# The long convolution of a hybrid decoder: four shifted copies in the rows, four weight blocks in the array's quarters

**Profile.** How to read it: one execution, slowest core, us unless ns; L and a number is a source line. 1 busy time by engine, 2 the same in 40 slices (tenths; PEclk the granted TensorE clock), 3 DMA queues, 4 the chain that set the end, 5 groups by cost and what they waited for, 6 DMA issues and landing times.

```text
span 2432.1 us, 33710 instructions; the slowest of 8 cores (2414.9 to 2432.1 us)
## 1 busy us (share of the span) xinstructions
PE 2163.7 (89%) x11964; PEld 1024.1 (42%) x12192; DVE 1231.4 (51%) x1279; ACT 1240.4 (51%) x1697; POOL 465.4 (19%) x540
## 2 busy tenths in 40 slices
PE   4989887978999999899997998889889999998895
PEld 1434444443434444344443454444433444443342
DVE  3453443354338870898054534343436497349823
ACT  1335887755465631545232578785456555243421
POOL 1100000010104440444010100001200244124420
PEclk9989999989999999999998999999999999999998
DMA  9645111663424553556465631054622455435633
GB/s 206 128 83 129 40 40 46 164 85 50 63 37 70 79 83 60 88 100 118 68 129 121 133 93 40 14 159 65 103 35 39 70 74 88 73 60 101 111 56 98
DMA packets 139810, 206.83 MB, mean 85 GB/s; under 512 B 56192, under 2 KB 70784, under 8 KB 139648
## 3 DMA queue, kind: packets, MB, share of 16 engines
q0 software_dynamic: 72160, 122.52, 34.7%
q1 hardware_dynamic: 67488, 82.14, 11.0%
HBM read 295.63 MB, written 23.07 MB: 131 GB/s over the span
## 4 chain that ended last, share of the span: by engine, by line
PE 60%; DVE 12%; issue 11%; ACT 10%; DMA 4%; SPq 3%; POOL 0%; DVEq 0%; ACTq 0%; POOLq 0%
PE psum L335 26%; PE psum L1220 12%; PE psum L324 7%; SPq L588 2%; PE psum L725 2%; PE psum L663 2%; DVE UU L1272 2%; DVE GT L1272 2%; PE psum L692 2%; DMA WS<-w_up 2%; PE psum L207 2%; PE psum L428 1%; PE psum L660 1%; ACT PP L761 1%; DVE XA L307 1%
## 5 line engine op out<-in xcount | busy, mean ns | idle before, releaser
L335 PE MATMUL psum<-HB,WS 128*128 128x512 bf16 x1631 | 365.6, 381 | 30.0 <-DVE UU L1269 21.9
L335 PE MATMUL psum<-HA,WS 128*128 128x512 bf16 x1632 | 360.7, 379 | 13.2 <-DMA WS<-w_up 6.8
L1220 PE MATMUL psum<-G,WD 128*128 128x512 bf16 x1380 | 307.0, 379 | 1.5
L374 ACT ACTIVATE SQY<-psum 128x1024 bf16<-128x1024 f32 x96 | 98.3, 1024 | 369.1 <-PE psum L1220 251.1
L1313 POOL TENSOR_TENSOR G<-GT,UU 128x1024 bf16<-128x1024 f32 x88 | 220.7, 2508 | 206.9 <-ACT GT L1245 94.1
L335 PEld LDWEIGHTS psum<-HB,WS 128*128 128x128 bf16 x1664 | 162.2, 98 | 230.3 <-issue 39.8
L335 PEld LDWEIGHTS psum<-HA,WS 128*128 128x128 bf16 x1664 | 161.8, 98 | 207.0 <-issue 13.8
L1220 PEld LDWEIGHTS psum<-G,WD 128*128 128x128 bf16 x1408 | 137.7, 98 | 166.2
L1235 ACT ACTIVATE GT<-psum,PAR 128x1024 f32<-128x1024 f32 x88 | 106.3, 1208 | 117.8 <-PE psum L335 75.3
L537 DVE TENSOR_TENSOR RT<-psum,CSN 128x512 f32<-128x512 f32 x128 | 80.9, 682 | 162.5 <-PE psum L324 161.5
L1272 DVE SCALAR_TENSOR_TENSOR GT<-psum,PAR,GT 128x1023 f32<-128x1023 f32 x88 | 112.7, 1281 | 96.4 <-ACT GT L1235 90.5
(11 more groups left out here) (151 smaller groups left out, 3144.5 us busy)
## 6 DMA issues: line engine op xcount, KB each, us to landing
WS<-w_up POOLq DMA_DIRECT2D x176, 256.0 KB, 3.9
WD<-w_dn POOLq DMA_DIRECT2D x64, 352.0 KB, 4.4
VR<-vd SPq DMA_DIRECT2D x24, 768.0 KB, 4.9
WS<-w_in POOLq DMA_DIRECT2D x64, 256.0 KB, 5.5
XA<-xT SPq DMA_DIRECT2D x16, 512.0 KB, 11.2
XB<-xT SPq DMA_DIRECT2D x16, 512.0 KB, 15.0
WS<-w_out POOLq DMA_DIRECT2D x32, 256.0 KB, 4.0
WS<-w_mkv POOLq DMA_DIRECT2D x32, 256.0 KB, 5.2
```

The costliest lines, as they stand in the source:

```text
L335: mm = pe.matmul(ps[b + tq], WS[:, s, kc, :], rhs(kc, tq), start=kc == 0, stop=kc == 7)
L374: act.activation(out=SQY[:, slot, :], in_=pair(bk.bank(tile)), func=AF.Square).then_inc(*bk.hit("sq", ("sq", nm, oc)))
L1220: mm = pe.matmul(ps[b + tq], WD[:, n % 3, i, :], G[:, gc, tbs(tq)], start=gc == 0, stop=gc == NGC - 1)
```

**Timings so far.**

| What | Value |
|---|---|
| profiled execution, its own time | 2433.7 us |
| its span (slowest core, core 0) | 2432.1 us |
| PE busy | 2163.7 us (89%) |
| DVE busy | 1231.4 us (51%) |
| ACT busy | 1240.4 us (51%) |
| POOL busy | 465.4 us (19%) |
| granted TensorE clock, core 0 | 0.969 |
| convolution matmuls, line 725 | x459 recorded, 124.3 us busy |
| `VR<-vd` loads on SP's queue | x24, 768.0 KB each, 4.9 us from issue to landing (median) |
| mixing stage of the two layers | about 209 to 412 us and 1395 to 1600 us of the span |

**Task.**

```python
D_MODEL, BATCH, SEQ, DEPTH = 1024, 8, 2048, 2
CONV_CH, CONV_KERNEL = 256, 31
DILATED_PATTERNS = ((128, 1), (512, 4), (2048, 16))
...
def causal_dwconv(x, w, b):
    k = w.shape[0]
    y = lax.conv_general_dilated(x, w[:, None, :], window_strides=(1,), padding=((k - 1, 0),),
                                 dimension_numbers=('NWC', 'WIO', 'NWC'),
                                 feature_group_count=x.shape[-1])
    return y + b

def conformer_conv_mixer(a_val, a_gate, w, b, ln_g, ln_b):
    u = a_val * jax.nn.sigmoid(a_gate)
    u = causal_dwconv(u, w, b)
    u = layer_norm(u, ln_g, ln_b)
    return jax.nn.silu(u)
```

**Patch.** The 31 taps are padded to 32. Tap `4 * part + i` of 32 channels becomes a block of 32 rows in a 128x32 weight matrix, so that one matmul applies four taps to 32 channels; four of them, for the four groups of 32 channels, write the four quarters of the output's partitions. There are 32 matmuls of 128x32 weights for a tile instead of 31 of 128x128, each still over 512 tokens. Their input `X4` holds 32 channels four times, shifted by a token each; SP makes it from `UPB` with 16 transfers within SBUF for each of the eight tiles of a layer, into a ring of three. DVE builds the weights (`TAPS`) in two operations a layer; the 62 activations of `act_diag` are gone. The loads of `VR` stand on the same queue, in a fixed order with the new transfers.

```diff
-            if h:
-                act_diag(act, l, i)
...
-    def act_diag(act, l, part):
-
-        if part == 0:
-            for w in bk.due("act", ("ident", l), ("par",), ("h", l, "mix_pre", 7, 1), *stored(l, 1)):
-                act.wait_ge(*w)
-        for n in range(8 * part, min(8 * part + 8, 62)):
-            ins = act.activation(out=DGS[:, n // 31, n % 31, :], in_=IDENT, func=AF.Identity, scale=par(l, "conv_w", n))
-            if n % 31 == 30:
-                ins.then_inc(*bk.hit("diag", ("diag", l, n // 31)))
...
+        if h:
+            dve_taps(dve, l)
...
+    def dve_taps(dve, l):
+
+        for w in bk.due("dve", ("ident", l), ("par",), ("h", l, "mix_pre", 7, 1), *stored(l, 1)):
+            dve.wait_ge(*w)
+        for ch in range(2):
+            c0 = PC["conv_w"] + 32 * ch
+            taps = PAR[:, l, c0:c0 + 32].unsqueeze(2).to_broadcast([128, 32, 32])
+            eye = EYE.unsqueeze(1).to_broadcast([128, 32, 32])
+            dve.tensor_tensor(out=TAPS[ch].rearrange("p c a j -> p (c a) j"), in0=eye, in1=taps, op=ALU.mult).then_inc(
+                *bk.hit("diag", ("diag", l, ch)))
...
     def pe_conv(pe, l, tb, ch, part):
 
         tile = ("conv", l, ch, tb)
+        n = 2 * tb + ch
         if part == 0:
             b, emptied = bk.open_tile(tile, at=6 + ch)
-            for w in bk.due("pe", *emptied, ("diag", l, ch), ("upad", l), ("glu", l, ch, tb)):
+            for w in bk.due("pe", *emptied, ("diag", l, ch), ("x4", l, n)):
                 pe.wait_ge(*w)
-        for j in range(4 * part, min(4 * part + 4, 31)):
-            mm = pe.matmul(ps[6 + ch], DGS[:, ch, j, :], UPB[:, ch, 2 + j + tb * TB:2 + j + (tb + 1) * TB], start=j == 0, stop=j == 30)
+        for c in range(4):
+            mm = pe.matmul(ps[6 + ch][32 * c:32 * c + 32, :], TAPS[ch][:, c, part, :], X4[:, n % 3, c, 4 * part:4 * part + TB],
+                           start=part == 0, stop=part == 7)
         if part == 7:
             mm.then_inc(*bk.hit("full", ("full", tile)))
...
     def sp_mix(sp, l):
 
-        for n in range(12):
-            p, pat = n // 3, (2, 0, 1)[n % 3]
-            slot, prev = bk.take("vr", 5, (p, pat)) if l == 0 else (bk.slot("vr", (p, pat)), [((n - 5) // 3, (2, 0, 1)[(n - 5) % 3])] if n >= 5 else [])
-            before = [("v_used", l, *key) for key in prev]
-            if n == 0:
-                before += [("v_out", l, blk) for blk in range(14, 16)] + [("full", ("a_val", l, 1, 1))]
-            if n == 2:
-                before += [("full", ("a_val", l, 1, 3))]
-            for w in bk.due("sp", *before):
-                sp.wait_ge(*w)
...
-            dst = VR[:, slot, :, :]
-            sp.dma_start(out=dst.rearrange("p (m r) c -> p m r c", m=4) if pat == 1 else dst, in_=src).then_inc(
-                *bk.hit("vr%d" % slot, ("v_in", l, p, pat), by=16))
+        for what, n in ([("x4", n) for n in range(3)] + [("v", n) for n in range(5)] + [("x4", 3), ("x4", 4), ("v", 5), ("v", 6), ("v", 7),
+                        ("x4", 5), ("x4", 6), ("v", 8), ("v", 9), ("v", 10), ("x4", 7), ("v", 11)]):
+            (sp_values if what == "v" else sp_taps)(sp, l, n)
...
+    def sp_taps(sp, l, n):
+
+        tb, ch = n // 2, n % 2
+        before = [("full", ("conv", l, ch_, tb_)) for tb_, ch_ in [((n - 3) // 2, (n - 3) % 2)] if n >= 3]
+        for w in bk.due("sp", ("upad", l), *[("glu", l, ch, i) for i in range(4)], ("h", l, "mix_pre", 7, 1), *stored(l, 1), *before):
+            sp.wait_ge(*w)
+        for c in range(4):
+            for i in range(4):
+                at = 2 + i + TB * tb
+                sp.dma_start(out=X4[32 * i:32 * i + 32, n % 3, c, :], in_=UPB[32 * c:32 * c + 32, ch, at:at + TB + 28]).then_inc(
+                    *bk.hit("xf%d" % (n % 3), ("x4", l, n), by=16))
...
+    def sp_values(sp, l, n):
+
+        p, pat = n // 3, (2, 0, 1)[n % 3]
+        slot, prev = bk.take("vr", 5, (p, pat)) if l == 0 else (bk.slot("vr", (p, pat)), [((n - 5) // 3, (2, 0, 1)[(n - 5) % 3])] if n >= 5 else [])
+        before = [("v_used", l, *key) for key in prev]
+        if n == 0:
+            before += [("v_out", l, blk) for blk in range(14, 16)] + [("full", ("a_val", l, 1, 1))]
+        if n == 2:
+            before += [("full", ("a_val", l, 1, 3))]
...
-    put("DGS", [128, 2, 31, 128], BF16, o)
-    put("VR", [128, 5, 16, 192], BF16, ha)
+    o = put("X4", [128, 3, 4, TB + 28], BF16, o)
+    put("TAPS0", [128, 4, 8, 32], BF16, o)
+    t["TAPS"] = [t["TAPS0"], t["TAPS1"]]
+    o = put("VR", [128, 5, 16, 192], BF16, ha)
+    put("UB", [128, HT], BF16, o)
...
-    cw = f(inp["conv_w"]).reshape(NL, 31, 2, 128).transpose(0, 3, 2, 1).reshape(NL, 128, 62)
-    par[:, :, PC["conv_w"]:PC["conv_w"] + 62] = cw
+    cw = np.zeros((NL, 32, 256), np.float32)
+    cw[:, 0:31] = f(inp["conv_w"])
+    cw = cw.reshape(NL, 8, 4, 8, 32).transpose(0, 2, 4, 3, 1).reshape(NL, 128, 64)
+    par[:, :, PC["conv_w"]:PC["conv_w"] + 64] = cw
```

More of the change, by code:

```diff
@@ L26 @@
 for _n, _w in [("g_mix_pre", 8), ("g_mix_post", 8), ("g_mem_pre", 8), ("g_mem_kv", 8), ("g_mem_post", 8),
-               ("g_ffn_pre", 8), ("g_ffn_post", 8), ("conv_w", 62), ("conv_b", 2), ("conv_ln_g", 2),
+               ("g_ffn_pre", 8), ("g_ffn_post", 8), ("conv_w", 64), ("conv_b", 2), ("conv_ln_g", 2),
                ("conv_ln_b", 2), ("lru_conv_w", 8), ("lru_conv_b", 2), ("lru_b_a", 2), ("lru_b_i", 2),
@@ L31 @@
     _o += _w
-NPAR = _o
+NPAR = -(-_o // 8) * 8
 W_IN_EXT = 2560
 SEMAPHORES = ["setup_sp", "setup_pool", "masks", "xin0", "xin1", "xin2", "xin3", "xin4", "sqv", "xst0", "xst1", "xre0", "xre1", "consts", "full", "sq", "rs", "h", "x",
-              "y", "ynorm", "ws0", "ws1", "ws2", "ws3", "wv", "gw", "csn0", "csn1", "ones_v", "rope", "rot", "mv0", "mv1", "mv2", "mv3", "vs", "vd0", "vd1",
+              "y", "ynorm", "ws0", "ws1", "ws2", "ws3", "wv", "gw", "csn0", "csn1", "ones_v", "rope", "rot", "mv0", "mv1", "mv2", "mv3", "xf0", "xf1", "xf2", "vs", "vd0", "vd1",
               "vr0", "vr1", "vr2", "vr3", "vr4", "pexp", "o_out", "rinv", "attn", "diag", "glu_s", "glu", "conv", "ln", "silu",
@@ L172, in program @@
         sb[n] for n in ("WV", "VS", "GW", "CSN", "RT", "QT", "KT", "VR", "PP", "P2", "OS", "R2", "CA"))
-    UPB, STG, DGS, SGT, AC, BG, BX, UB, U, T1, T2, T3 = (sb[n] for n in ("UPB", "STG", "DGS", "SGT", "AC", "BG", "BX", "UB", "U", "T1", "T2", "T3"))
+    UPB, STG, X4, TAPS, EYE, SGT, AC, BG, BX, UB, U, T1, T2, T3 = (sb[n] for n in ("UPB", "STG", "X4", "TAPS", "EYE", "SGT", "AC", "BG", "BX", "UB", "U", "T1", "T2", "T3"))
     SQ = SQY.rearrange("p a t -> p (a t)").rearrange("p (a t) -> p a t", a=4)
@@ L508, in dve_project @@
                 dve.wait_ge(*w)
+            dve.memset(UPB[:, :, 32 + S:], 0.0)
             dve.memset(UPB[:, :, 0:32], 0.0).then_inc(*bk.hit("glu", ("upad", l)))
@@ L552, in pool_project @@
             *bk.hit("wv", ("wv", l), by=16))
-        pool.dma_start(out=IDENT, in_=dr["ident"]).then_inc(*bk.hit("setup_pool", ("ident", l), by=16))
+        pool.dma_start(out=IDENT, in_=dr["ident"][:, 0:128]).then_inc(*bk.hit("setup_pool", ("ident", l), by=16))
+        pool.dma_start(out=EYE, in_=dr["ident"][:, 128:160]).then_inc(*bk.hit("setup_pool", ("ident", l), by=16))
         for a in range(4):
@@ L1012, in sp_mix @@
             sp.dma_start(out=MT[:, c, :], in_=dr["memT"][c * 128:(c + 1) * 128, :]).then_inc(*bk.hit("memx", ("memx", l), by=16))
+    def sp_taps(sp, l, n):
[16 more added lines that the diff above has]
+            before += [("full", ("a_val", l, 1, 3))]
+        for w in bk.due("sp", *before):
+            sp.wait_ge(*w)
+        src = dr["vd"][p]
+        if pat == 0:
+            src = src.rearrange("(j k) c -> k j c", k=128)
+        elif pat == 1:
+            src = src.rearrange("(m k r) c -> k m r c", m=4, k=128)
+        else:
+            src = src.rearrange("(k r) c -> k r c", k=128)
+        dst = VR[:, slot, :, :]
+        sp.dma_start(out=dst.rearrange("p (m r) c -> p m r c", m=4) if pat == 1 else dst, in_=src).then_inc(
+            *bk.hit("vr%d" % slot, ("v_in", l, p, pat), by=16))
     def CROSS(h):
@@ L1494, in sbuf_map @@
     o = put("MEAN", [128, 128], BF16, o)
-    o = put("CST", [128, 32], F32, o)
+    o = put("CST", [128, 24], F32, o)
     o = put("SQY", [128, 2, HT], BF16, o)
@@ L1501, in sbuf_map @@
     z = o
-    o = put("UPB", [128, 2, 32 + S], BF16, xa)
+    o = put("UPB", [128, 2, 40 + S], BF16, xa)
     o = put("BX", [128, 2, 4 + S], F32, o)
@@ L1506, in sbuf_map @@
     o = put("AC0", [128, 2, TB], F32, o)
-    put("UB", [128, HT], BF16, o)
+    put("TAPS1", [128, 4, 8, 32], BF16, o)
     t["STG"] = []
@@ L1532, in sbuf_map @@
     o = put("AC1", [128, 2, TB], F32, o)
+    put("EYE", [128, 32], BF16, o)
     t["AC"] = [t["AC0"], t["AC1"]]
@@ L1561, in build_once @@
                         ("w_dn", [NL, 8, 128, NGC, 128]), ("cos", [128, S]), ("sin", [128, S]), ("msk", [128, 2 * TB]),
-                        ("ident", [128, 128])):
```

(3 more changed lines are left out.)

**Outcome.** Change in run time: +1.0%.

The changed kernel took 2454.99 and 2460.18 us, the kernel before 2431.85 to 2436.39 us; the ratio is 1.0101, with a 95% interval of 1.0078 to 1.0125.

The account below looks back on a forecast made before the run. PE and ACT were taken to limit the mixing stage in turn; each layer loses 17 to 22 us at its start and gets 15 to 25 back, nearly nothing on balance: 2437 us, range 2400 to 2480.

Parts of the forecast that it names:

- The quarters side by side: Convolution in the mixing stage: an eighth of a tile, four matmuls, falls from 1.04 to 0.3 to 0.5 us.
- PE time freed, 35 to 45 us a layer: Mixing stage: convolution quarters running side by side free 35 to 45 us of PE a layer.
- The 15 to 25 us a layer that this would bring: Mixing stage: only 15 to 25 us a layer counted as gained, since ACT's 150 us stay, unevenly loaded.
- The stall of 17 to 22 us a layer: Mixing stage's start: new transfers on SP's queue delay the VR loads, so each layer loses 17 to 22 us.
- The 62 activations worth nothing: The 62 activations that vanish lie where PE is the limit, so removing them gains nothing.
- The way it would end slower, no overlap of the quarters, at about 2490 us: Mixing-stage convolution: 256 matmuls cost PE what 248 did, the stall stays, about 2490 us; chance of over 2% slower 0.16.

**Why the prediction was right or wrong.**

**What the measured outcome comes from.** The change makes the kernel 1.01% slower because 48 small transfers stand on SP's queue ahead of the first load of the attention's values (the loads of `VR`). They hold the queue for 31.31 us in each layer, and PE stands still until the loads behind them land. Cut the mixing stage in two: its start, from PE's first score matmul to its first values matmul on the second load (pattern 0), and its rest, from there to the output projection. The start grew from 14.3 to 34.9 us a layer, and the rest gained 7.8 us. With the first three loads moved ahead of the second and third tile of `X4`, and nothing else altered, the kernel took 2425.73 us against 2432.9 for the kernel before, ratio 0.9958. With 4 transfers a tile instead of 16, the same bytes and order, it took 2416.95 us against 2432.17, ratio 0.9936; that kernel leaves out the spreading of the channel groups over the rows that the convolution needs.

**The quarters side by side: right.** It was expected that an eighth of a tile would fall from 1.04 to 0.3 to 0.5 us on PE; it fell from 0.87 to 0.33 us, start to next start (the 1.04 holds the latency of the last matmul). The Trainium skill, "TensorEngine Tiling (Array Packing)", section "Theoretical Speedup", gives up to four times for a dimension of at most 32; the trace has 2.6 times, between matmuls of other array shapes.

**PE time freed, 35 to 45 us a layer: right for the convolution's own rows, not for PE as a whole.** In the changed kernel's trace the convolution holds 24.94 us of PE in the rest of the first stage; with whole-array weights in the same kernel it held 62.66 us, 37.7 more. But PE's whole busy time there fell only from 195.59 to 177.16 us, by 18.4. Part of the difference stands in the rows of the matmuls just ahead of the convolution. One step of PE on core 2 after the change, values matmuls, convolution, gate, masks:

```profile
259.63 1.05 PE L695 MATMUL psum<-PP,VR 128*128 128x128 bf16 x8
260.61 0.40 PE L729 MATMUL psum<-X,TAPS 128*32 128x512 bf16 x4
260.94 0.39 PE L754 MATMUL psum<-UB,GW 128*128 128x512 bf16 x1
261.17 0.59 PE L663 MATMUL psum<-MSK,IDENT 128*128 128x512 bf16 x2
```

and the same kind of step in the kernel before:

```profile
237.65 1.05 PE L692 MATMUL psum<-PP,VR 128*128 128x128 bf16 x8
238.49 1.07 PE L725 MATMUL psum<-UPB,DGS 128*128 128x512 bf16 x4
239.40 0.38 PE L749 MATMUL psum<-UB,GW 128*128 128x512 bf16 x1
239.61 0.59 PE L660 MATMUL psum<-MSK,IDENT 128*128 128x512 bf16 x2
```

The convolution itself is shorter by 0.58 us (0.33 against 0.91), but it starts 0.98 us after the values matmuls instead of 0.84, so the step gains 0.42 us (1.54 against 1.96). Over all cores the median time from the last values matmul to the first of the convolution is 0.24 us with quarters and 0.11 us with whole-array weights in the same kernel. In the changed kernel's trace 41 of a layer's 64 eighths follow values matmuls directly; times 0.13 us that is an estimated 5 us a layer. What else kept PE busy isn't taken apart here.

**The 15 to 25 us a layer that this would bring: wrong, and this is the step that failed.** The mechanism was named (ACT's time stays, and its load is uneven), but the term was sized by taking about half of 35 to 45 us. Measured: the rest of the stage fell from 223.4 to 215.6 us, 7.8 us against before, and by 9.0 us against the whole-array weights. PE was spared about 18 us and not 38, and about half of that became waiting: ahead of the masks PE waited 15.1 us for ACT's exponentials with whole-array weights, and 23.4 us with quarters. One such step on core 2 of the changed kernel, first ACT's timeline:

```profile
277.36 1.01 ACT L766 ACTIVATE PP<-psum 128x1024 bf16<-128x1024 f32 x1
278.26 1.14 ACT L868 ACTIVATE T<-T,CST 128x1024 f32<-128x1024 f32 x1
279.49 1.06 ACT L871 ACTIVATE T<-T 128x1024 f32<-128x1024 f32 x1
280.46 1.01 ACT L766 ACTIVATE PP<-psum 128x1024 bf16<-128x1024 f32 x1
```

then PE's convolution and the masks behind it, where a bracket is a wait and what ended it:

```profile
277.12 0.40 PE L729 MATMUL psum<-X,TAPS 128*32 128x512 bf16 x4
278.51 0.59 PE L663 MATMUL psum<-MSK,IDENT 128*128 128x512 bf16 x2 [0.99 <-ACT PP L766]
```

and the same two in the kernel before:

```profile
255.88 1.03 PE L725 MATMUL psum<-UPB,DGS 128*128 128x512 bf16 x4
257.37 0.59 PE L660 MATMUL psum<-MSK,IDENT 128*128 128x512 bf16 x2 [0.46 <-ACT PP L761]
```

ACT goes from the exponential through the recurrence's gates to the next exponential with no gap of 0.1 us, 3.10 us from one exponential to the next; in the kernel before, the same step (256.22 to 259.32 us) took 3.10 us as well. The shorter convolution only lengthened PE's wait. That ACT sets the pace in such steps is shown by the run that cut 10.2 us of ACT's work in the rest of the stage and left PE's instructions (half the columns of most gate operations were left out): the stretch fell by 10.4 us, and the kernel's ratio to before from 1.0101 to 1.0022. It isn't ACT alone: with 8 of the 31 taps in the kernel before, the stage fell by 16.4 us a layer (ratio 0.9817), so in other steps, like the one with 0.42 us gained, PE does set the pace.

**The stall of 17 to 22 us a layer: right.** It was worked out from 0.62 us for a transfer of 32 rows and three tiles ahead of the first load; the trace has 0.65 us and a start longer by 20.6 us. The first convolution matmul came at 214.95 us (forecast about 215) and the first read of the values at 239.55 us (forecast around 240). What the forecast left out is the second load: PE could go on with it only at 246.09 us, after one more wait of 4.67 us, with five loads on the way together.

**The 62 activations worth nothing: in line with the traces.** ACT's total fell from 1240.4 to 1206.6 us; the gap between the two mixing stages, which holds the second layer's projection, changed from 943.0 to 941.7 us.

**The way it would end slower, no overlap of the quarters, at about 2490 us: not what happened.** The kernel ended slower, by 1%, with the overlap there. The kernel whose matmuls were really put one after another took 2472.2 us, so the forecast price of that case was high by 18 us.

**What stays open.** In the rest of the stage the granted clock on core 2 was 0.88 with quarters, 0.96 with whole-array weights and 0.95 before. Narrow weights aren't needed for the lower clock: with 8 of 31 taps in the kernel before, all of them whole-array matmuls, it was 0.90 in that stretch. How much of what PE was spared went into the lower clock, no run held apart.

**What to carry to other kernels.**

A busy share of 87% on one engine, as PE had in this stage, doesn't say what its time is worth: look at single steps, see who waits for whom, and take as gain only the steps in which the freed engine was the last to arrive. Compare the engine's whole busy time before and after, and not only the rows that were made shorter: the matmuls ahead of the new ones took part of the gain. Transfers that a change adds to a queue were priced here mostly by their number, and what stands behind them in the order waits for all of them; put the loads with the nearest reader first, or make the transfers few. Here a gain spread over a stage, 7.8 us, was outweighed by a stall of 20.6 us at its entrance, where nothing else could go on.

**What the runs showed of the hardware.**

A transfer within SBUF of 32 rows of 1080 bytes held SP's queue for 0.65 us, and one of 128 such rows for 0.83 us: four times the bytes for 1.3 times the price.

Four matmuls with 32 columns of weights in the array's four quarters took 0.33 us from the first's start to the next instruction's, one with the whole array 0.21 us, four one after another 0.87 us. Ahead of the quarters the last values matmul held PE longer: 0.24 us to the next start, 0.11 us ahead of whole-array weights (medians over all cores).

The granted clock of PE on core 2 was 0.63 from 207 to 240 us, where it waited 6.4 us for the first tile and 12.1 us for the first load (the window below), 0.88 in the rest of the stage with quarters, 0.96 there when only the width of the convolution's weights was changed back, and 0.90 in the kernel before with 8 of 31 taps:

```profile
207.00:240.00 33.00, 14.46 (x98) 4.59 (x96) 5.88 (x11) 8.24 (x11) 0.53 (x1) 0.63 0.42 98
```

Before, the scores and masks of the first steps ran at 2.4 GHz (clock 1.00 from 207 to 222 us, with no wait in between); after, a pair of mask matmuls took 1.03 us instead of 0.59 just behind the first wait, at 215.50 us.
